# An unused tile grows from 32 to 96 bytes per partition

### Which function is being tuned?

```python
# layers 0 and 1
x = x + 0.5 * swiglu(rmsnorm(x, ffn1_norm[l]), ...)      # 1024 -> 2816 -> 1024
h = rmsnorm(x, mix_norm[l]); proj = h @ w_in[l]
mixed = concat([multiscale_pool(...), dilated_mixture_attention(...)])
x = x + mixed @ w_out[l]
x = x + 0.5 * swiglu(rmsnorm(x, ffn2_norm[l]), ...)
# layer 2
z = rmsnorm(x, norm_mix_w) @ w_in
mix = concat([rmsnorm(gmlp_group(...)), rmsnorm(nsa_group(...))])
x = x + mix @ w_o
x = x + (silu(h @ w_gate) * (h @ w_up)) @ w_down
return rmsnorm(x, final_norm_w)
```

### Which lines change?

The unused tile room has 24 floats per partition in place of 8. Every tile that is allocated behind it begins 64 bytes later: the large ones at 128 modulo 256 in place of 64 modulo 256. No instruction is added, removed or reordered.

```diff
         rc = sb("rc", [P, NQ])
         nrc = sb("nrc", [P, NQ])
-        room = sb("room", [P, 8])
+        room = sb("room", [P, 24])
```

### What does the profiler show before the change?

One profiled execution on the slowest core, in us unless ns is written; L12 is line 12 of the kernel. 1 busy time (PEld: TensorE's weight loads), 2 busy tenths in 40 slices (PEclk: granted clock), 3 DMA queues, 4 the chain that ended last, 5 costly groups with the idle time before them and its releaser, 6 DMA issues.

```text
span 2541.1 us, 31390 instructions
## 1 busy us (share of the span) xinstructions
PE 2479.8 (98%) x12336; PEld 2024.2 (80%) x12336; DVE 1609.5 (63%) x2021; ACT 1068.0 (42%) x1695; POOL 730.3 (29%) x426
## 2 busy tenths in 40 slices
PE   8999999999999999999999999999999988999998
PEld 7887888778888788887887778887887766888787
DVE  8887427768887327886137668887326655788712
ACT  5554114655554215554015555554213564555410
POOL 1001665432000560002665531001664323000154
PEclk9999999999999999999999999999999999999999
DMA  4331222113322223231222112432233111233122
GB/s 176 114 117 67 91 91 75 59 42 108 116 86 97 84 91 125 92 124 64 95 93 65 59 51 105 143 107 76 83 100 125 59 34 42 95 113 118 65 91 75
DMA packets 52386, 229.49 MB, mean 90 GB/s; under 512 B 7184, under 2 KB 10128, under 8 KB 39056
## 3 DMA queue, kind: packets, MB, share of 16 engines
q1 hardware_dynamic: 50528, 225.66, 26.0%
q10 hardware_dynamic: 1712, 1.82, 0.2%
HBM read 225.36 MB, written 2.10 MB: 90 GB/s over the span
## 4 chain that ended last, share of the span: by engine, by line
PE 91%; DVE 5%; ACT 2%; issue 1%; DMA 0%; DVEq 0%; SPq 0%; ACTq 0%
PE bank L926 13%; PE bank L925 13%; PE bank L927 13%; PE bank L803 12%; PE bank L801 12%; PE bank L802 12%; PE bank L949 2%; PE bank L1036 2%; PE bank L1021 2%; PE bank L875 1%; PE bank L877 1%; PE bank L876 1%; PE bank L1005 1%; DVE rstd L2008 1%; PE bank L1006 1%
## 5 line engine op out<-in xcount | busy, mean ns | idle before, releaser
L756 POOL TENSOR_SCALAR wh<-raw 128x1024 fp32r<-128x1024 f32 x192 | 212.4, 1106 | 1770.7 <-PE bank L927 1128.2
L759 POOL TENSOR_TENSOR wl<-raw,wh 128x1024 fp32r<-128x1024 f32 x192 | 471.4, 2455 | 16.0
L801 PE MATMUL bank<-act_all,wh 128*128 128x512 f32 (+1 forms) x902 | 357.9, 397 | 3.1 <-POOL wl L759 3.1
L803 PE MATMUL bank<-act_all,wl 128*128 128x512 f32 (+1 forms) x902 | 351.8, 390 | 0.0
L802 PE MATMUL bank<-act_all,wh 128*128 128x512 f32 (+1 forms) x902 | 350.3, 388 | 0.0
L2028 DVE SCALAR_TENSOR_TENSOR x<-bank,x 128x512 f32<-128x512 f32 x63 | 43.3, 687 | 408.9 <-PE bank L803 408.8
L1522 ACT ACTIVATE wh<-rawa 128x1024 fp32r<-128x1024 f32 x135 | 143.2, 1061 | 169.4 <-PE bank L927 161.0
L925 PE MATMUL bank<-wh,ss 128*128 128x512 f32 x540 | 213.2, 395 | 0.0
L927 PE MATMUL bank<-wl,ss 128*128 128x512 f32 x540 | 212.8, 394 | 0.0
L926 PE MATMUL bank<-wh,ss 128*128 128x512 f32 x540 | 212.8, 394 | 0.0
L2089 DVE TENSOR_TENSOR wl<-rawa,wh 128x1024 fp32r<-128x1024 f32 x135 | 165.1, 1223 | 60.7 <-ACT wh L1522 60.7
(11 more groups left out here) (374 smaller groups left out, 5454.5 us busy)
## 6 DMA issues: line engine op xcount, KB each, us to landing
raw<-in_stream SPq DMA_DIRECT2D x192, 512.0 KB, 3.4
rawa<-in_gu SPq DMA_DIRECT2D x60, 1024.0 KB, 4.8
raw<-in_gu SPq DMA_DIRECT2D x40, 1024.0 KB, 4.8
raw<-in_gu_small SPq DMA_DIRECT2D x20, 512.0 KB, 3.4
x<-in_x SPq DMA_DIRECT2D x8, 256.0 KB, 6.0
w1k<-in_w1k SPq DMA_DIRECT2D x1, 2048.0 KB, 7.9
w1v_low<-in_w1v SPq DMA_DIRECT2D x1, 1024.0 KB, 5.5
w1v_high<-in_w1v SPq DMA_DIRECT2D x1, 1024.0 KB, 7.6
```

The costliest lines, as they stand in the source:

```text
L756: nc.gpsimd.tensor_scalar(wh[:, h % 2, :, :], src, 1.0, 1.0, ALU.mult, ALU.mult)\
L759: nc.gpsimd.tensor_tensor(wl[:, h % 2, :, :], src, wh[:, h % 2, :, :].bitcast(F32), ALU.subtract).then_inc(split_done, 1)
L801: mm = nc.tensor.matmul(bank, wh[:, slot, k, :], rh, start=start, stop=False)
L803: return nc.tensor.matmul(bank, wl[:, slot, k, :], rh, start=False, stop=stop)
```

### How long did it take before?

| | before |
|---|---|
| time, median of 3 runs | 2,542.91 us (2,541.54 to 2,545.0) |
| profiled execution, its time | 2,542.93 us |
| profiled execution, its span | 2,541.1 us |
| mean granted TensorE clock | 0.991 |
| TensorE matmuls, busy | 2,479.8 us (98%), 12,336 instructions |
| TensorE weight loads, busy | 2,024.2 us (80%) |
| VectorE busy | 1,609.5 us (63%) |
| ScalarE busy | 1,068.0 us (42%) |
| GpSimd busy | 730.3 us (29%) |
| HBM traffic over the span | 90 GB/s |

### Did it help?

New time over old: 1.002, so close to no change.

| | before | after |
|---|---|---|
| time, median of 17 runs | 2,542.91 us (2,537.18 to 2,549.45) | 2,548.55 us (2,544.64 to 2,550.05) |
| ratio to before, 95% interval | | 1.002 (1.0012 to 1.0029) |
| profiled execution, time / span | 2,542.93 / 2,541.1 us | 2,549.55 / 2,547.8 us |
| mean granted TensorE clock | 0.991 | 0.992 |
| TensorE matmuls, busy | 2,479.8 us | 2,490.3 us |

The kernel became slower by about 0.2%. All engines have the same instructions in the same order. Lines of the page of the changed kernel: the span, the engines' busy time, and the shares of the chain that ended last.

What follows compares the result with a forecast made beforehand. The prediction took TensorE to bound the kernel, 91% of the chain of waits that ended last. It added 0 us for the feeders and 0 us for TensorE to 2,542.9 us: 2,543 us, range 2,531 to 2,556.

Steps and rivals of the forecast that it cites:

- only a change in how long matmuls take, or a feeder that TensorE waits for, can count: Whole kernel: TensorE is 91% of the chain that ended last, so a layout change counts only through matmul durations or TensorE's waits.
- the feeders: Engines that supply TensorE, such as VectorE: claimed not to notice the tiles' new places, term 0 us.
- the subtraction that it was read from: VectorE's subtraction: 1,223 ns reading rawa, which moves, and 1,225 ns reading raw, which stays.
- the term for TensorE: Matmuls with moved and unmoved tiles: durations claimed not to change with placement, 0 us.
- 392, 395 and 396 ns: Product times: streaming wx 392, streaming wh past weights from ss 395, roles reversed (xh moves, wh stays) 396.
- x, wh and wl lie at 0 modulo 256: Tiles ahead of the moved ones: claimed to stay at 0 modulo 256 if the first tile starts there.
- The way to a slower time: Streams of act_all, xh and wx lose 3 ns on each of 4,602 products at 128 modulo 256: 13.8 us, giving 2,557 us.
- The likeliest case: Whole kernel: time within 0.2% of before, chance 0.55.
- the case that was given 0.23: Whole kernel: slower by over 0.2%, chance 0.23.

### Why was the prediction right in its range and wrong in its cause?

The main cause: TensorE's pace depends on the distance between the operand that it streams and its weights, modulo 256 bytes, and the change moved that distance from 64 to 128 for the unit products, the products of act_all, xh and mh with the split weights wh and wl (L801 to L803). Paired matmul by matmul, these took 11.0 us more (2.5 ns on each of 4,359 intervals), waits gave part of it back, and the span rose by 6.7 us. With the distance put back by moving wh and wl 64 bytes as well, while the moved tiles stayed modulo 256, the down projections ran at 229 ns again and the kernel took 2,537.2 us; with the distance made 0, once by moving the tiles and once by moving wh and wl alone, it took 2,513.0 and 2,514.0 us; with the changed phase kept but 256 bytes further, 2,547.6 us, 1.0015 of before. That the time fell within the forecast range is luck as far as the pace goes: the forecast put the effect of the placement at 0 us, and the effect was small beside the range.

The unit products stream activations past wh and wl as weights; the gate and up projections (L925 to L927) stream wh, wl and wx past the sums of activations ss and ea. Start to start, 512 columns, by distance, from the traces of the kernel before, the changed one and the variants:

| streamed minus weights, modulo 256 | pace, ns | seen in |
|---|---|---|
| 0 | 226.7 | wx past ss, at the end of each of its runs in every layout looked at (the last 7 of 12 before, 9 after, 2 with the unused tile at 160 bytes); nearly all unit products and gate and up products when wh and wl lay level with the moved tiles |
| 64 | 228.9 or 233.3 | unit products before; 226, 229, 232 ns also for wh past ss with the unused tile at 160 bytes |
| 128 | 232.4 in the down projections, 233.2 to 233.4 in some shorter stretches (wh past ss 233.1) | unit products after; wh past ss after |
| 192 | 233.3 | wh past ss before; unit products with the unused tile at 160 bytes |

- That only a change in how long matmuls take, or a feeder that TensorE waits for, can count: right. TensorE was busy 98% of the span in both kernels, and the unit products carried the loss.
- That the feeders would not notice the new places, 0 us: right for the subtraction that it was read from (1,223 and 1,225 ns in both kernels). As a term of the sum it was not 0: the intervals over 300 ns, which hold the waits, fell by 4.6 us, 3.6 us of it waits for VectorE's split weights, most likely because the new pace shifted the engines' work against one another.
- That the term for TensorE is 0, because 392, 395 and 396 ns are of the size that neighbours on the queue make: this step failed. They held the effect. 392 and 395 ns belonged to distances 0 and 192, and with the distance made 0 the product that streams wh past ss fell from 395 to 390 ns. The durations also hid the size: from start to start these two differ by 6.6 ns. The change cost 2.5 ns on each of 4,359 intervals of the unit products, on an engine that is hardly ever idle, which is 11.0 us. The forecast compared tiles by where each lies; it had to compare the two operands of one product.
- That x, wh and wl lie at 0 modulo 256 if the first tile starts there: they lie at 128 in the built program. Nothing hung on it, since only the distance counts.
- The way to a slower time, 4,602 products losing 3 ns each for 13.8 us and 2,557 us: right in kind and direction, wrong in three points. The products that stream wx lost nothing (-0.7 us), because wx and the sums ss moved together. The products of mh, which lost 1.9 us, were left out. And the kernel before was not at its quick pace throughout: at distance 64 a whole down projection runs either at 228.9 or at 233.3 ns, 2.1 us apart, and its profile had four of five at the quick one.
- The rest of the sum: the products past ss and ea took 1.7 us less, all other matmuls 2.6 us more, the intervals at the lower clock 1.5 us less, and the first matmul started 0.9 us later.

The range of 2,531 to 2,556 us held 2,548.55 us. The likeliest case, a time within 0.2%, was missed by a little: the medians are 0.22% apart (ratio 1.002, interval 1.0012 to 1.0029), which is the case that was given 0.23.

The two paces of the kernel before also fit its wider spread. Executions with the same granted clock of 0.992 took 2,539.9 to 2,547.0 us (11 runs of the kernel before) and 2,547.7 to 2,550.1 us (12 runs of the changed kernel): the changed kernel has one pace in its down projections and less spread. That the one comes from the other was not shown run by run. Open stays what selects the pace at distance 64, and what in the chip makes the distance count: the runs show the dependence, not the mechanism. Nor do they tell whether the weights that count are those of the product under way or those loaded meanwhile for the next, as both lie at the same place modulo 256.

### What carries over to other kernels?

Where TensorE is busy 98% of the time, compare the start-to-start interval of equal matmuls across the traces, stretch by stretch; a few nanoseconds that look like noise in group means can be a property of the layout. Of the four distances tried here (0, 64, 128 and 192 bytes) the best had the streamed operand and the weights of a product at the same address modulo 256 bytes, worth 1.2%, and one tile of padding set it for two kinds of product at once. A layout with two paces needs many runs, or a count by stretch, before a time difference of 0.2% can be read.

### What did the runs show of the hardware that was not expected?

- One instruction stream settles into fixed sequences of intervals: 226, 229, 232 ns; 233, 233, 234; 237, 229 in turn; or 226, 227, 227, according to the distance. In the changed kernel the mean of the products of act_all with wl is 232.3 ns while VectorE, ScalarE and GpSimd all rest, 232.2 ns beside GpSimd alone and 232.5 ns beside GpSimd and VectorE, so the pace does not come from the reading of these engines. The Trainium skill, "SBUF — State Buffer", section "SBUF: two separate sides", says that TensorE's ports wait for no other engine; this agrees. The Trainium skill, "TensorE: Matmul & The Clock Gate", section "Step-by-step: what each phase is for", gives TensorE two independent read ports, one for the streamed operand and one for the weights. Here the pace changed by 2 to 7 ns with the relation of these two operands' addresses, so the two reads were not without effect on one another; by what way is not shown.
- VectorE was busy 12.1 us less after the change, though its work was the same. One operation that reads two SBUF operands (L2015) had a median of 1,257 ns before and 476 ns after. Its operands are tiles that the change did not move. In the kernel before one of them falls into a long GpSimd subtraction; VectorE, then GpSimd (start us, us):

```profile
581.40 2.62 DVE L2015 SCALAR_TENSOR_TENSOR a<-x,gains,a 128x256 fp32r<-128x256 f32 x1
```

```profile
581.29 2.45 POOL L759 TENSOR_TENSOR wl<-raw,wh 128x1024 fp32r<-128x1024 f32 x1
```

After the change the same operation starts after GpSimd's has ended at 582.41 us, and takes a fifth:

```profile
582.61 0.47 DVE L2015 SCALAR_TENSOR_TENSOR a<-x,gains,a 128x256 fp32r<-128x256 f32 x1
```

```profile
579.69 2.72 POOL L759 TENSOR_TENSOR wl<-raw,wh 128x1024 fp32r<-128x1024 f32 x1
```

The same section of "SBUF — State Buffer" in the Trainium skill describes a port pair that VectorE and GpSimd hold in turn for a whole instruction; the two pairs of rows agree with it. GpSimd's next split starts when a product of L803 on TensorE is done with the weights before, so TensorE's pace sets when the two meet. In each of the three layouts in which all down projections and the products of mh ran at 232 ns or more (the changed kernel, the same phase 256 bytes further, and the unused tile at 160 bytes) the median of this operation was 475 to 476 ns, VectorE was busy 1,597 to 1,598 us, and two waits of 1.6 us that TensorE has behind such stretches were gone; in the other five, the kernel before among them, it was 1,252 to 1,260 ns, VectorE was busy 1,605 to 1,610 us, and the two waits (1.5 to 1.7 us) were there. That the shorter operations removed the waits is the likely link, not one that a run tested.
